# Four differences of x blocks moved from VectorE to GpSimd in a macaron layer kernel

### Which function is being tuned?

```python
SEQ = D_MODEL = 1024
D_FF = 2816

def _swiglu(h, w_in, w_out):
    gate, up = jnp.split(h @ w_in, 2, axis=-1)
    return (jax.nn.silu(gate) * up) @ w_out

x = x + 0.5 * _swiglu(_rmsnorm(x, norm_ffn1[l]), w_ffn1_in[l], w_ffn1_out[l])
...
```

### What does the change do?

The four subtractions leave VectorE's program and stand in GpSimd's, after the constants. The operands are the same. Each waits for the one before it: the second overwrites an input of the first, the third reads the result of the first, and the fourth the result of the third. ScalarE's waits on `t_added` keep their counts.

```diff
@@ GpSimd, after the constants
+            def block_sum(dst, a, b):
+                return pool.tensor_tensor(out=bt[:, dst, :, :], in0=bt[:, a, :, :], in1=bt[:, b, :, :],
+                                          op=ALU.subtract)
+
+            pool.wait_ge(x_copied, NT // 2)
+            block_sum(0, 1, 0).then_inc(t_added, 1)
+            pool.wait_ge(t_added, 1)
+            block_sum(1, 3, 1).then_inc(t_added, 1)
+            pool.wait_ge(t_added, 2)
+            block_sum(3, 3, 0).then_inc(t_added, 1)
+            pool.wait_ge(t_added, 3)
+            block_sum(2, 2, 3).then_inc(t_added, 1)
@@ VectorE
             lo_raw(1, 0, A11)
             lo_raw(1, 1, A21)
-            dve.wait_ge(x_copied, NT // 2)
-            sub(bt[:, 0, :, :], bt[:, 1, :, :], bt[:, 0, :, :]).then_inc(t_added, 1)
-            dve.wait_ge(t_added, 1)
-            sub(bt[:, 1, :, :], bt[:, 3, :, :], bt[:, 1, :, :]).then_inc(t_added, 1)
-            dve.wait_ge(t_added, 2)
-            sub(bt[:, 3, :, :], bt[:, 3, :, :], bt[:, 0, :, :]).then_inc(t_added, 1)
             plain_evac(0)
             hidden_pair(0)
             lo_raw(1, 2, A12)
             lo_raw(1, 3, A22)
             t_lo("T2", 3, 1)
-            dve.wait_ge(t_added, 3)
-            sub(bt[:, 2, :, :], bt[:, 2, :, :], bt[:, 3, :, :]).then_inc(t_added, 1)
             lo_raw(2, 0, A11)
             lo_raw(2, 1, A12)
             weight_sums(2)
```

### Where does the old version spend its time?

How to read it: one execution, slowest core, us unless ns; L and a number is a source line. 1 busy time by engine, 2 the same in 40 slices (tenths; PEclk the granted TensorE clock), 3 DMA queues, 4 the chain that set the end, 5 groups by cost and what they waited for, 6 DMA issues and landing times.

```text
span 922.1 us, 11593 instructions; the slowest of 8 cores (918.3 to 922.1 us)
## 1 busy us (share of the span) xinstructions
PE 907.4 (98%) x4446; PEld 761.6 (83%) x4446; DVE 673.3 (73%) x1006; ACT 453.2 (49%) x697; POOL 7.4 (1%) x23
## 2 busy tenths in 40 slices
PE   8999999999999999999999999999999999999997
PEld 6987888888888888888888888888889998768885
DVE  5699767677676767667558877678836876879996
ACT  7744434343434344433444444466623634678773
POOL 0000000000000000000000000000200000000000
PEclk9999999999999999999999999999999999999999
DMA  8122243633321332212898222332402424789970
GB/s 266 55 69 103 100 139 104 204 109 112 123 103 69 125 106 112 103 69 80 299 312 305 104 88 92 124 127 81 148 6 92 169 101 167 236 305 299 344 269 23
DMA packets 28440, 134.69 MB, mean 146 GB/s; under 512 B 2561, under 2 KB 2625, under 8 KB 16866
## 3 DMA queue, kind: packets, MB, share of 16 engines
q1 hardware_dynamic: 27746, 132.45, 42.0%
q10 hardware_dynamic: 288, 0.79, 0.3%
q0 software_dynamic: 352, 0.73, 0.3%
HBM read 113.25 MB, written 20.71 MB: 145 GB/s over the span
## 4 chain that ended last, share of the span: by engine, by line
PE 91%; DVE 5%; DMA 2%; ACT 1%; issue 1%; SPq 0%; DVEq 0%; ACTq 0%
PE ps L1806 84%; DMA x_nat<-in_x 2%; PE ps L2139 1%; PE ps L2029 1%; DVE bt L1152 1%; DVE xc_T L1141 1%; DVE op L1141 1%; DVE blocks L1135 1%; PE ps L2131 1%; PE ps L2093 1%; PE ps L2114 0%; PE ps L2031 0%; PE ps L1843 0%; PE ps L2222 0%; DVE blocks L1152 0%
## 5 line engine op out<-in xcount | busy, mean ns | idle before, releaser
L1806 PE MATMUL ps<-xc_T,op 128*128 128x512 f32 x960 | 224.5, 389 | 0.7 <-ACT part L680 0.6
L1806 PE MATMUL ps<-xc_B,op 128*128 128x512 f32 (+1 forms) x1008 | 216.8, 371 | 3.2 <-DVE xc_B L1141 3.2
L1806 PEld LDWEIGHTS ps<-xc_T,op 128*128 128x128 f32 x960 | 180.0, 188 | 38.9 <-ACT part L680 1.5
L1806 PE MATMUL ps<-op,op 128*128 128x512 f32 x924 | 209.7, 389 | 0.0
L1806 PEld LDWEIGHTS ps<-xc_B,op 128*128 128x128 f32 x1008 | 177.7, 190 | 35.4 <-DVE xc_B L1141 3.7
L1806 PEld LDWEIGHTS ps<-op,op 128*128 128x128 f32 x924 | 173.4, 188 | 36.2 <-DVE op L1141 0.2
L680 ACT ACTIVATE op<-raw 128x512 fp32r<-128x512 f32 x205 | 127.1, 624 | 88.5 <-PE ps L1806 86.7
L1141 DVE TENSOR_TENSOR op<-raw,op 128x512 fp32r<-128x512 f32 x205 | 139.6, 688 | 39.1 <-ACT op L680 38.8
L680 ACT ACTIVATE part<-ps 128x512 f32<-128x512 f32 x80 | 47.8, 597 | 123.6 <-PE ps L1806 123.6
L680 ACT ACTIVATE op<-zone 128x512 fp32r<-128x512 f32 x77 | 48.6, 631 | 101.1 <-PE ps L1806 98.5
L1141 DVE TENSOR_TENSOR op<-zone,op 128x512 fp32r<-128x512 f32 x77 | 53.2, 691 | 48.5 <-ACT op L680 48.3
(11 more groups left out here) (205 smaller groups left out, 927.7 us busy)
## 6 DMA issues: line engine op xcount, KB each, us to landing
raw<-in_w_in SPq DMA_DIRECT2D x43, 1024.0 KB, 7.7
raw<-hidden SPq DMA_DIRECT2D x14, 1024.0 KB, 4.8
hidden<-blocks SPq DMA_DIRECT2D x11, 1280.0 KB, 5.7
raw<-in_w_out SPq DMA_DIRECT2D x11, 1024.0 KB, 12.0
zone<-in_w_out SPq DMA_DIRECT2D x8, 1024.0 KB, 12.3
raw<-in_wm_in SPq DMA_DIRECT2D x8, 1024.0 KB, 4.8
hidden<-blocks SPq DMA_DIRECT2D x11, 512.0 KB, 2.7
raw<-hidden SPq DMA_DIRECT2D x7, 768.0 KB, 4.2
```

The source lines that it names most:

```text
L1806: ins = pe.matmul(dst, w_of(a, k), x_of(b, k), start=first and k == ks[0] and (a, b) == PASSES[0], stop=last and k == ks[-1] and (a, b) == ...
```

### How fast was the old version?

| | before |
|---|---|
| median of 3 runs | 963.23 us |
| lowest and highest | 924.03 and 1029.18 us |
| profiled execution, its own time | 923.92 us |
| its span (slowest of 8 cores) | 922.1 us |
| TensorE busy (PE) | 907.4 us, 98% |
| VectorE busy (DVE) | 673.3 us, 73% |
| ScalarE busy (ACT) | 453.2 us, 49% |
| GpSimd busy (POOL) | 7.4 us, 1% |
| chain that ended last | PE 91%, DVE 5%, DMA 2%, ACT 1% |

### What was expected?

TensorE was taken to set the pace where the change acts. To the profiled 923.92 us came VectorE's chain 0.4 us later, growing TensorE's wait from 0.6 to about 1 us, and 1 us for interference: 925.5 us, range 920 to 968.

### Did it help?

New time over old: 1.0085, so slower.

| | before | after |
|---|---|---|
| median of the runs | 943.63 us (4 runs) | 931.49 us (4 runs) |
| lowest and highest | 922.77 and 1029.18 us | 931.30 and 931.94 us |
| ratio, 95% interval | | 1.0085 [1.0072, 1.0099] |
| profiled execution, its own time | 923.92 us | 931.94 us |
| its span (slowest of 8 cores) | 922.1 us | 930.1 us |

The ratio corresponds to 7.9 us. The two profiled spans differ by 8.0 us.

A forecast was written before the change was run, and what follows sets the result against it.

The forecast's parts named there:

- No change beyond 2%: Whole kernel: time stays within 2% of before, chance 0.95; faster by over 2% 0.02, slower by over 2% 0.03.
- The range from 920 to 968 us: Whole kernel's time; wide above because the three times before spread from 924.03 to 1029.18 us with nothing changed.
- The sum behind it: Whole kernel: 923.92 us profiled, VectorE's chain 0.4 us later, 1 us for engines interfering, giving 925.5 us.
- GpSimd's price: Each moved subtraction on GpSimd: 2.15 ns a column for two reads and a write, about 4.5 us for 2048 columns.
- The third difference at about 57 us: GpSimd's third chained subtraction, which T2's high part needs, ready at about 57 us; ScalarE took it at 54.02 before.
- T2's high part at about 59.1: T2's high part ends near 59.1 us, so its low part starts 2.7 us later than at 56.38 us.
- VectorE's row of instructions without gaps, up to the gating of step 1, comes out 0.4 us later: VectorE's packed chain to the gating at 70.25 us: T2's low part 2.7 us later, a 2.29 us subtraction gone.
- TensorE waits about 1 us ahead of its first product with a difference: TensorE's wait for a ScalarE copy, before the product at 74.95 us, grows from 0.6 to about 1 us.
- T2's low part, forecast at 59.1 us: On VectorE, T2's low part starts when its high part ends, 2.7 us later than at 56.38 us.
- One microsecond more for the two engines getting in each other's way: Allowance of 1 us on the whole time for GpSimd and VectorE getting in each other's way.
- its way to slower: GpSimd and VectorE hold each other up, subtractions take 9 us, TensorE waits until about 89 us: 938 us, inside 2%.

### Why was the prediction right in its class and wrong in its middle?

**The main cause.** The kernel became 7.9 us slower because each GpSimd subtraction held up a short VectorE subtraction with two SBUF operands until it was over. VectorE's two low parts for step 1 took 9.59 us in place of 1.29, TensorE waited 6.34 us for the second, and the wait dropped its clock from 2.4 to 1.2 GHz for some 5 us, worth about 2.3 us more. The 0.62 us that TensorE had waited later, for a ScalarE copy, was gone. 6.34 + 2.3 - 0.62 = 8.0 us: the first product with a difference stands at 82.93 us in place of 74.95, and the spans differ by 8.0 us. The spans compared are those of different cores, so the agreement to a tenth is in part luck: on the eight cores of the changed kernel the wait was 6.33 to 6.35 us, but the clock's part 1.4 to 2.6. With the differences left on VectorE and two useless subtractions of the same size on GpSimd the pair took 9.65 us, TensorE waited 6.4 us, and the kernel took 932.1 us in the one run that can be compared, against 931.5 with the change.

**No change beyond 2%: held, the loss inside it not.** The ratio is 1.0085. The predicted 925.5 us was 6 us too low. The range from 920 to 968 us held the time, but it was drawn wide for the spread of the times before and says nothing for the mechanism. The sum behind it had 1.6 us of loss, off by a factor of five. (Its terms, 0.4 and 1 us on 923.92, make 925.3 and not 925.5; that slip of 0.2 us changes nothing.)

**GpSimd's price, estimated at 4.5 us a subtraction from a memset and an affine select: right to about 10%.** The four took 4.61, 4.82, 4.90 and 4.96 us. The Trainium skill, GPSIMD Engine Reference, section 3.1, states 4497 ns for a float32 `tensor_tensor` of this length and 2293 ns on VectorE; the rows lie 2 to 10% above the first figure and at 2.29 us for the second.

**The third difference at about 57 us, T2's high part at about 59.1: right.** It was ready at 57.5 us, and ScalarE's copy ended at 57.52 + 1.92 = 59.4 us.

**VectorE's row of instructions without gaps, up to the gating of step 1, comes out 0.4 us later, and TensorE waits about 1 us ahead of its first product with a difference: this step failed.** It moved VectorE's instructions at their old lengths and watched only for results that come late. The instructions that lost time take nothing from GpSimd: the first two low parts need a weight tile and ScalarE's high part. That row ended at 74.67 + 0.68 = 75.35 us in place of 69.65 + 0.69 = 70.34, 5.0 us later: about 8.3 us more for the first two low parts, 1.6 for the difference of hidden blocks, 4.4 for the next two low parts, less the 9.2 us taken off. T2's low part, forecast at 59.1 us, started at 63.61, behind that second pair, 5.72 us long. TensorE's wait was in another place too: 6.34 us at 46.87, ahead of step 1, and none ahead of the first product with a difference. VectorE then stood idle for 2.87 us before the gating, for a ScalarE result that hangs on step 1's products, so the 5.0 us cost TensorE nothing more.

**One microsecond more for the two engines getting in each other's way: the term that was mis-sized.** It measured 6.3 us of wait and 2.3 us of clock. A VectorE instruction of 0.69 us that starts inside a GpSimd subtraction ends about 0.55 us after it, so its price is what is left of the 4.6 to 5 us, and the next one is caught by the next subtraction. The prediction had the two engines holding each other up as its way to slower, but priced it by GpSimd subtractions that grow to 9 us, for 938 us in all; they hardly grew (at most 4.96 us), and the loss fell on VectorE's short instructions.

**Which instructions are caught.** Beside GpSimd's subtractions VectorE's multiplications with one operand in PSUM kept 0.69 us each, 2.76 us for four. With four memsets on GpSimd in the same stretch, 7.42 us of writing, the pair of low parts took its old 1.29 us. So in these runs it took two SBUF operands on VectorE's side and, on GpSimd's, a subtraction, which reads SBUF, where the memset only writes. This is what the Trainium skill, SBUF — State Buffer, section "Who interferes with whom", states: a VectorE instruction with two SBUF inputs contends with a GpSimd instruction that reads SBUF, not with one that only writes. The trace agrees, in both halves of the rule. The page also says that the one that starts first keeps the port for its whole instruction; in these rows GpSimd came first by 0.4 to 0.5 us each time and VectorE lost 4 us. The other order, a long VectorE subtraction ahead of GpSimd's, was not tried.

**The clock.** With 26 dropped matmuls put into the wait, 5.96 us of work, TensorE's granted clock stayed at 1.00 and the 120 products behind it took 27.5 us, against 29.78 us in the changed kernel, with the low parts as late as there. The whole kernel then stood at 1.0067 [1.0048, 1.0087] of the kernel before; this overlaps the change's interval, so the 2.3 us are shown by the stage and not by the time of the slowest core. The median span over all cores shows it more clearly: 925.7 us with the dropped matmuls, 927.7 us in the changed kernel, and 928.2 us with the two useless subtractions, taken on the same chip as the 925.7. Half the rate after an idle stretch is also what the Trainium skill, TensorE: Matmul & The Clock Gate, Part 1, describes; the rows have 0.50 after 6.34 us of idleness.

**Would a later start have saved it?** No. With GpSimd's block held back until the first two low parts were made they took 1.29 us again, but the second pair took 9.98 us and TensorE waited 6.97 us in the middle of step 1; cores 4 to 7 took 937.2 us, where the kernel before, beside it on the same chip, took 928.0. GpSimd's four subtractions fill 19.5 us, and TensorE needs low parts from VectorE at either place that was tried. Whether a single difference with a far deadline, T4's, could move alone was not tried.

### What carries over to other kernels?

Before work moves to GpSimd, list the VectorE instructions that will run beside it: as measured here, each one with two SBUF operands that starts inside a GpSimd subtraction is to be counted with the rest of that GpSimd instruction's length, whatever data it works on. Long GpSimd instructions beside short urgent VectorE ones were the costly pairing: 9.2 us of freed VectorE time cost 8.3 us of hold-up on two instructions that TensorE was waiting for. Then compare each caught instruction with the time at which TensorE needs it, and add the lower clock that follows a long wait (2.3 us behind the 6.34 us here).

### What did the runs show of the hardware?

- A VectorE subtraction of 0.69 us that starts inside a GpSimd subtraction took 4.69 and 4.98 us and ended 0.54 and 0.56 us after it; GpSimd took 4.61 us for its first and up to 4.96 us for later ones, so nearly all of the loss fell on VectorE, which came second.
- VectorE's next instruction didn't slip in behind the first: a GpSimd subtraction began at 47.69 us, VectorE's second low part at 48.09, and the two engines went on in turn, one VectorE instruction with two SBUF operands for each of the four GpSimd subtractions.
- GpSimd memsets of 128x2048, 7.42 us for four, cost VectorE's two-operand subtractions nothing.
- A wait of 6.34 us on TensorE brought its granted clock to 0.50, and on the slowest core it stayed there for the first 5 us of the products behind it. With the wait filled by dropped matmuls, down to 0.46 us, the clock stayed at 1.00.
